# Six feed-forward pairs of two more layers by seven half products, with the conditioning jobs placed anew

**Profiler page.** How to read it: one execution, slowest core, us unless ns; L and a number is a source line. 1 busy time by engine, 2 the same in 40 slices (tenths; PEclk the granted TensorE clock), 3 DMA queues, 4 the chain that set the end, 5 groups by cost and what they waited for, 6 DMA issues and landing times.

```text
span 2335.4 us, 45344 instructions
## 1 busy us (share of the span) xinstructions
PE 2273.7 (97%) x18566; PEld 2174.2 (93%) x18566; DVE 1577.4 (68%) x2863; ACT 964.8 (41%) x2081; POOL 299.3 (13%) x362
## 2 busy tenths in 40 slices
PE   8999999999998999999999999999899999999999
PEld 6999999978887999999999999998788889999999
DVE  5588858666667756667576786767666677888623
ACT  4222233455566522223342222334555564555523
POOL 0000002321103400001220000123211143000000
PEclk9999999999999999999999999999999999999999
DMA  8355645422223145455524564551333331333322
GB/s 272 117 170 172 179 124 167 122 75 81 76 78 101 37 125 154 138 143 156 145 64 140 170 178 143 150 149 45 108 111 102 92 93 46 85 97 103 97 76 72
DMA packets 392799, 277.66 MB, mean 119 GB/s; under 512 B 11137, under 2 KB 349857, under 8 KB 392593
## 3 DMA queue, kind: packets, MB, share of 16 engines
q1 hardware_dynamic: 385792, 254.77, 37.7%
q0 software_dynamic: 6800, 19.99, 3.0%
HBM read 263.48 MB, written 12.81 MB: 118 GB/s over the span
## 4 chain that ended last, share of the span: by engine, by line
PE 85%; DVE 8%; issue 2%; DMA 2%; ACT 2%; SPq 1%; POOL 0%; DVEq 0%; ACTq 0%; POOLq 0%
PE lin L1219 55%; PE lin L1576 10%; PE lin L1415 7%; PE lin L1239 2%; PE ps_s L1630 2%; PE ps_o L1711 2%; PE ps_t L1652 1%; DVE acc L2499 1%; PE ps_s L1415 1%; DMA raw<-in_ffn_w_down 1%; DVE w_lo L2377 1%; SPq L971 1%; PE ps_t L1599 1%; DVE h_lo L2616 1%; PE ps_s L1295 1%
## 5 line engine op out<-in xcount | busy, mean ns | idle before, releaser
L2377 DVE TENSOR_TENSOR w_lo<-raw,w_hi 128x1024 fp32r<-128x1024 f32 (+1 forms) x272 | 331.2, 1221 | 190.4 <-ACT w_hi L1826 189.5
L1219 PE MATMUL lin<-h_hi,w_hi 128*128 128x272 f32 x2096 | 453.1, 289 | 2.8 <-DVE w_lo L2377 2.0
L1219 PE MATMUL lin<-h_hi,w_lo 128*128 128x272 f32 x2096 | 450.7, 288 | 0.0
L1219 PE MATMUL lin<-h_lo,w_hi 128*128 128x272 f32 x2096 | 449.2, 288 | 0.0
L1826 ACT ACTIVATE w_hi<-raw 128x1024 fp32r<-128x1024 f32 (+1 forms) x272 | 280.2, 1038 | 200.9 <-DMA raw<-in_ffn_w_down 147.9
L1219 PEld LDWEIGHTS lin<-h_hi,w_hi 128*128 128x128 f32 x2096 | 335.6, 188 | 4.8 <-issue 2.6
L1219 PEld LDWEIGHTS lin<-h_lo,w_hi 128*128 128x128 f32 x2096 | 335.9, 188 | 0.0
L1219 PEld LDWEIGHTS lin<-h_hi,w_lo 128*128 128x128 f32 x2096 | 334.0, 189 | 0.0
L2499 DVE SCALAR_TENSOR_TENSOR acc<-raw,silu_c,acc 128x512 f32<-128x512 f32 x448 | 312.6, 756 | 0.0
L1219 PE MATMUL lin<-act_hi,w_hi 128*128 128x272 f32 x1280 | 280.6, 289 | 4.4 <-DVE w_lo L2377 4.1
L1219 PE MATMUL lin<-act_hi,w_lo 128*128 128x272 f32 x1280 | 277.8, 288 | 0.0
(11 more groups left out here) (424 smaller groups left out, 4266.5 us busy)
## 6 DMA issues: line engine op xcount, KB each, us to landing
raw<-in_w_ada SPq DMA_DIRECT2D x128, 512.0 KB, 3.9
raw<-in_ffn_w_gate SPq DMA_DIRECT2D x88, 512.0 KB, 4.1
raw<-in_ffn_w_up SPq DMA_DIRECT2D x88, 512.0 KB, 3.9
raw<-in_ffn_w_down SPq DMA_DIRECT2D x64, 448.0 KB, 4.2
raw<-in_ffn_w_down SPq DMA_DIRECT2D x32, 512.0 KB, 5.2
raw<-in_w_in_ab SPq DMA_DIRECT2D x24, 512.0 KB, 3.8
raw<-in_w_in_c SPq DMA_DIRECT2D x24, 512.0 KB, 3.8
start_w<-in_w_ada SPq DMA_DIRECT2D x16, 512.0 KB, 11.9
```

What stands on the lines that cost most here:

```text
L1219: m = nc.tensor.matmul(out[a], w_tile(w, k), mv[:, k0 + k, half(a)], start=first and k == 0 and n == 0, stop=last and k == u["tiles"] - 1 ...
L2377: nc.vector.tensor_tensor(w_all(w_l, u["tiles"]), src, w_all(w_h, u["tiles"]).bitcast(F32), ALU.subtract).then_inc(lo_done, 1)
```

**Old kernel.**

| what | value |
|---|---|
| median of the runs | 2334.61 us |
| span of the profiled execution | 2335.4 us |
| TensorE busy | 2273.7 us, 97% |
| VectorE busy | 1577.4 us, 68% |
| ScalarE busy | 964.8 us, 41% |
| chain that ended last: TensorE, VectorE | 85%, 8% |
| `acc` operations of the jobs (L2499) | x448, 312.6 us, mean 756 ns |
| low parts of the weights (L2377) | x272, 331.2 us, mean 1221 ns |

**Computes.**

```python
x = _sub_out(x, mod, 0, g_post, _swiglu(h, wg, wu, wd), 0.5)     # feed-forward, D 1024, D_FF 2816
x = _sub_out(x, mod, 1, g_post, mixer(h), 1.0)                   # mixers A and B, or C
x = _sub_out(x, mod, 2, g_post, _swiglu(h, wg, wu, wd), 0.5)
# h = _sub_in(x, mod, i, g_pre); _swiglu: (silu(h @ wg) * (h @ wu)) @ wd
# mod = silu(c) @ w_ada + b_ada: shift, scale and gate of each sub-layer, 2 x 9216 columns
```

**Modification.** Pairs 6 to 11 of j = 2 and of j = 3 are also done by seven. The jobs are placed anew: 9 behind pairs and 5 behind down units in j = 0 (before 8 and 4), 4 and 5 in j = 2 (before 6 and 3), 4 and 5 in j = 3 (before 8 and 3). Behind down units the fifth job follows without a gap, and jobs in j = 2 and 3 there come each 4 units instead of each 5. As jobs run further ahead of their use, the gates alternate over three buffers. TensorE's turn of a job may fall in the second group of down units.

```diff
-GU_JOBS = {0: {f: 4 + i for i, f in enumerate((4, 6, 8, 10, 12, 14, 16, 18))},
-           2: {f: 16 + i for i, f in enumerate((4, 7, 10, 13, 16, 19))},
-           3: {f: 25 + i for i, f in enumerate((4, 6, 8, 10, 12, 14, 16, 18))},
+GU_JOBS = {0: {f: 4 + i for i, f in enumerate((3, 5, 7, 9, 11, 13, 15, 17, 19))},
+           2: {f: 18 + i for i, f in enumerate((12, 14, 16, 18))},
+           3: {f: 27 + i for i, f in enumerate((12, 14, 16, 18))},
            5: {}}
-DN_JOBS = {0: {4 * i: 12 + i for i in range(4)}, 2: {5 * i: 22 + i for i in range(3)},
-           3: {5 * i: 33 + i for i in range(3)}, 5: {}}
-SEVEN = {5: range(5, FT)}
+DN_JOBS = {0: {4 * i: 13 + i for i in range(5)}, 2: {4 * i: 22 + i for i in range(5)},
+           3: {4 * i: 31 + i for i in range(5)}, 5: {}}
+SEVEN = {2: range(6, 12), 3: range(6, 12), 5: range(5, FT)}
...
 def gate_at(j):
 
-    return 2 if j == NSUB - 1 else j % 2
+    return j % 3
...
-                        if part == 0 and i in sums_behind:
-                            turn_job(sums_behind[i], j)
+                        if part < 2 and i + part * len(groups_of[0]) in sums_behind:
+                            turn_job(sums_behind[i + part * len(groups_of[0])], j)
```

**Predicted.** TensorE was taken to set the pace in the pairs of j = 2 and 3. The terms -16.4 + 2 + 8.4 gave -6 us, leaned to -7: 2327.6 us, between 2319 and 2337 us.

**Effect.** New time over old: 1.005, so close to no change.

The changed kernel took 2347.39 us (median of 4 runs, 2346.39 to 2348.23) against 2336.03 us of the kernel before beside it; the ratio is 1.005, 95% interval 1.0038 to 1.0062. It is slower by 11 us, where 2327.6 us was forecast.

A forecast was written before the change was run, and what follows sets the result against it.

The forecast's parts named there:

- The gain of the pairs: Pairs 6 to 11 of j = 2 and 3: 12.00 us falls to 10.63, saving 1.37 us each, 16.4 us for twelve.
- the entries: Start of each block of pairs by seven in j = 2 and 3: TensorE waits, 1 us a layer, 2 us lost.
- The ninth job among the pairs of j = 0: Pairs of j = 0: one more job costs nothing TensorE sees, as the same number of turns is done in all.
- The term for the jobs behind the down units: Down units of j = 0, 2, 3: five jobs without a gap wait about 4.2 us each; 1.0, 3.6, 3.8 more, 8.4 us.
- The strongest other side: VectorE falls behind in new pairs (12 us) and last down units; nothing saved, about 10 us lost, 2344 us; slower: chance 0.11.

**Why the prediction was wrong.**

The forecast was 2327.6 us, 7 us faster; the change is 11 us slower (2347.39 against 2336.03 us, ratio 1.005, 1.0038 to 1.0062). The main cause is the placing of five conditioning jobs without a gap behind the down units of three layers: it lengthened the three down projections by 6.0, 8.8 and 8.8 us, 23.6 us in all, against 15.8 us by which the two stretches of pairs became shorter. With the new job places alone and the pairs of the two layers plain the kernel took 2360.62 us, 24 us more than before.

**The gain of the pairs** was right in its mechanism and nearly in its size. Forecast were 1.37 us a pair, 16.4 us, less 2 us for the entries (TensorE's wait where a block of such pairs begins), so 14.4 us. With the same job places, twelve pairs by seven instead of plain ones gave 13.2 us (2347.39 against 2360.62 us), 6.7 and 6.1 us in the two stretches. The pairs kept their pace, 10.61 us in the mean, with VectorE's extra 0.7 us in them; the entries, with one wait of TensorE of 1.1 us a layer, cost 1.5 and 2.1 us instead of 1 us each (8.2 us for six pairs less what the stretch gave). Beside the kernel before, the stretches are 7.6 and 8.2 us shorter, from 274.0 to 266.4 and from 272.8 to 264.6 us, but 0.9 and 2.1 us of that come with plain pairs too, as two and four jobs, each with a turn of 0.36 us, have left them.

**The ninth job among the pairs of j = 0**, where eight stood before, was forecast to cost TensorE nothing. From the first gate matmul to the first down matmul the stretch took 272.1 instead of 271.7 us, which is about the ninth job's turn; the number of turns in the whole kernel is the same, as forecast, so this is made up elsewhere.

**The term for the jobs behind the down units** is the step that failed, in its size: 8.4 us were forecast, 23.6 were measured. It took the wait for low parts of a layer with four jobs (3.2 us), raised it to 4.2 us for five, and used it for all three layers. Three things were wrong with that.

- One kind of wait was taken for the cost of a stage. In the trace before, the down projection of j = 0, with four jobs without a gap, was already 4.1 us longer than that of j = 2 with three spread out (141.4 against 137.3 us), while the waits differed by 2.6 us. The length of the stage was there to be read. It also holds what is no wait: 0.36 us for each job's turn on TensorE.
- The fifth job is not one more of the same kind. Its four pieces stand behind units 16 to 19 of 24, and the units from 19 on are done for one half of the tokens at a time, 21 matmuls of about 0.125 us, 2.6 us a unit, while VectorE has a split (1.1 us) for each and, behind each of the first two of these splits, a piece (2.7 us). New kinds of wait came up there (for the low parts of the first two such units, up to 1.5 us, and 1.2 us to turn the job), and these last units took 4.2, 4.4 and 3.9 us more, 12.5 us of the 23.6. With the fifth job left out the kernel took 2330.05 us; with its loads kept and only VectorE's work gone, 2332.79 us. So it is VectorE's work.
- The losses of the body, the 19 units before (1.8, 4.5 and 4.9 us), come mostly from a queue, not from the amount of work. The program gives SyncE the loads in one order. A weight's load, whose buffer was free at 1142.19 us, stood behind a piece's load that waited for a multiplication until 1144.85, was issued at 1145.29, and then needed 5 us to land, 1.1 us on ScalarE and 1.1 us on VectorE. VectorE splits that weight before it takes the piece that was loaded ahead of it. With the same work and only each piece loaded behind the next weight instead of before it, the kernel took 2332.07 us, 15.3 us less than the changed kernel, and the three down projections 12.7 us less. The bodies then took 107.8 to 107.9 us, against 111.4, 107.2 and 107.2 before the change. With that order and no fifth job it took 2322.46 us.

**The strongest other side** was half right: it named the fifth job at the serial end of the layer, but gave as its first reason that the new pairs would slow to 12 us, which they did not. That its 2344 us came near is partly luck: it left out the order of the loads.

The two mixers, which the change does not touch, took 1.1 us more each, and that is no work of the change as far as the runs show. The profiled execution of the changed kernel had a granted clock of 0.84 at 715 to 725 us, 0.79 at 1620 to 1625 and 0.83 at 1655 to 1665, where the kernel before had 1.00 at the same places of the two stages, so stretches of TensorE at 1.2 GHz fall there; the 0.83 at 1675 to 1685 us has its like before, at 1665 to 1675. In the six other kernels, with the same mixers, mixers A and B took 319.4 to 320.0 us (320.5 in the changed kernel) and mixer C 338.3 to 341.7 us (340.5), so most of this is what executions differ by. That the clock makes up the whole 2.2 us was not tested.

Not settled: how much the pairs by seven give with no job moved at all. The run meant for it (2330.28 us, with five jobs left out) had a remnant of a job on VectorE just before each block of pairs, and its pair stretches were 2.4 us a layer longer than the changed kernel's. How the lengthening in the last units divides between the split and the piece on VectorE was not tested either.

**What to carry to other kernels.**

Work that is moved off a stretch must be priced where it lands, by the length of that stage beside one without it and not by one kind of wait, and anew for every change in how fast the critical engine takes its units. Where loads share one queue and one ring of buffers, load in the order in which the consumer uses and frees them: a load that waits for a slow release holds up all behind it.

**What the runs showed of the hardware.**

VectorE's operations with two inputs in SBUF run longer beside GpSimd's. A piece's four operations took 2.73 us alone and 3.77 us with GpSimd's sums of that unit beside them (VectorE, then GpSimd, in the down projection of j = 2 of the changed kernel). Two of the four took 1.26 us instead of 0.75, and each ended 0.5 us after the end of the GpSimd operation that was running when it began:

```profile
1128.05 2.73 DVE L2499 SCALAR_TENSOR_TENSOR acc<-raw,silu_c,acc 128x512 f32<-128x512 f32 x4
...
1134.99 3.77 DVE L2499 SCALAR_TENSOR_TENSOR acc<-raw,silu_c,acc 128x512 f32<-128x512 f32 x4
```

```profile
1135.69 1.35 POOL L1067 TENSOR_TENSOR xy<-x,y 128x272 f32<-128x272 f32 x1 [13.09 <-ACT y L1863]
1137.12 1.10 POOL L1075 TENSOR_TENSOR sums<-sums,xy 128x272 f32<-128x272 f32 x1
```

The Trainium skill, SBUF — State Buffer, section "SBUF: two separate sides", says that a VectorE operation with two SBUF inputs and a GpSimd operation that reads SBUF lock a port pair against each other, the second waiting for the first; the trace agrees with its 1.04 us. So a piece of a conditioning job is dearer in a unit after which the sums of an output block are taken.
